# Keys and outputs of a gated-linear-attention mixer: transposes by TensorE or by DMA

### Which function is being tuned?

```python
def gated_linear_attention(q, k, v, log_a):
    ...
    q_e = qc * jnp.exp(b)
    k_e = kc * jnp.exp(-b)
    k_s = kc * jnp.exp(b_last - b)
    att = jnp.where(causal, jnp.einsum('bnhid,bnhjd->bnhij', q_e, k_e), 0.0)
    o_intra = jnp.einsum('bnhij,bnhjv->bnhiv', att, vc)
    inc = jnp.einsum('bnhjd,bnhjv->bnhdv', k_s, vc)
    ...
    o = o_intra + jnp.einsum('bnhid,bnhdv->bnhiv', q_e, states)
...
        o_b = rms_norm(o_b.astype(x.dtype), b_out_norm_w[layer]).reshape(bsz, t, B_V_WIDTH)
        o_b = o_b * jax.nn.silu(b_gate)
        y_b = jnp.einsum('bte,ed->btd', o_b, w_b_proj[layer])
        merged = jax.nn.sigmoid(m_a) * y_a + jax.nn.sigmoid(m_b) * y_b
        x = x + jnp.einsum('btd,de->bte', merged, w_out[layer])
    return rms_norm(x, final_norm_w)
```

### What does the change do?

In all groups but the first the keys are transposed by a DMA from KE to KTOK, issued from SP once KE is written and the last group's state products are done. In the groups 1 to 6 the outputs are transposed by a DMA into a new tile OBT, two buffers, and VectorE reads them there. KTOK's order becomes head, block. On SP the queue's order is changed to make room for the new issues. On VectorE the final scaling of a group's second block (`c_fin(n0 - 1)`) goes behind `qe` and `ke` of the next group.

```diff
+        OBT = [sb("obt%d" % i, [128, 8, 128], BF16) for i in range(2)]
...
-        KTOK = r1b[:, 2, 1024:2048].rearrange("p (b h d) -> p b h d", b=2, h=4)
+        KTOK = r1b[:, 2, 1024:2048].rearrange("p (h b d) -> p h b d", h=4, b=2)
...
@@ TensorE, inc(n, pair)
                 if pair == 0:
-                    e.wait_ge(s["a_kT"], n // 2 + 1)
+                    if n < 2:
+                        e.wait_ge(s["a_kT"], 1)
+                    else:
+                        e.wait_ge(s["dkT"], 16 * (n // 2))
...
-                    m = e.matmul(pk4[:, hh * 256:(hh + 1) * 256], lhsT=KTOK[:, n % 2, h, :],
+                    m = e.matmul(pk4[:, hh * 256:(hh + 1) * 256], lhsT=KTOK[:, h, n % 2, :],
...
@@ TensorE, order of a group
                 att(n0)
-                kT(g)
+                if g == 0:
+                    kT(g)
                 GB(2 * g)
...
-                obT(n0)
+                if g == 0 or not nxt:
+                    obT(n0)
                 if nxt:
                     V(n0 + 2)
                     V(n0 + 3)
                 if g:
                     OUT(n0 - 2)
-                obT(n1)
+                if g == 0 or not nxt:
+                    obT(n1)
...
@@ VectorE, obT(n)
-                e.wait_ge(s["p_ob"], n + 1)
+                if g == 0 or g == NG - 1:
+                    e.wait_ge(s["p_ob"], (0 if g == 0 else 2) + b + 1)
+                else:
+                    e.wait_ge(s["dob%d" % b], 16 * g)
...
-                t2 = tp8.rearrange("p (h t) i -> p h t i", t=2)
+                t2 = (tp8 if g == 0 or g == NG - 1 else OBT[b][:]).rearrange("p (h t) i -> p h t i", t=2)
...
@@ VectorE, order of a group
-                if g and nxt:
-                    c_fin(n0 - 1)
                 if nxt:
                     qe(g + 1)
                     ke(g + 1)
+                if g and nxt:
+                    c_fin(n0 - 1)
...
@@ SP
+            def kT(g):
+                e.wait_ge(s["v_ke"], g + 1)
+                e.wait_ge(s["p_inc"], 4 * g)
+                e.dma_start_transpose(out=KTOK.rearrange("p h b d -> p (h b) d"), in_=KE.rearrange("p h t -> p (h t)")
+                                      ).then_inc(s["dkT"], 16)
+
+            def obT(n):
+                b = n % 2
+                e.wait_ge(s["v_ob"], n + 1)
+                if n >= 4:
+                    e.wait_ge(s["v_obT"], n - 1)
+                e.dma_start_transpose(out=OBT[b][:], in_=OB[b]).then_inc(s["dob%d" % b], 16)
...
             for g in range(NG):
+                by_dma = 0 < g < NG - 1
+                if g:
+                    kT(g)
+                if g > 1:
+                    c_store(2 * g - 3)
+                    c_load(2 * g - 2)
                 if g == 0:
                     y_store(2 * NG - 2)
                     y_load(0)
+                else:
+                    y_load(2 * g)
+                if by_dma:
+                    obT(2 * g)
+                if g > 1:
+                    c_load(2 * g - 1)
+                if g == 0:
                     y_store(2 * NG - 1)
                     y_load(1)
                 else:
-                    y_load(2 * g)
                     y_load(2 * g + 1)
+                if by_dma:
+                    obT(2 * g + 1)
                 if g + 4 < NG:
                     h_reload(g + 4)
                 if g:
                     c_store(2 * g - 2)
-                    c_load(2 * g)
-                    c_store(2 * g - 1)
-                    c_load(2 * g + 1)
+            c_load(NBLK - 2)
+            c_store(NBLK - 3)
+            c_load(NBLK - 1)
             c_store(NBLK - 2)
```

More of the change, by code:

```diff
@@ L29 @@
 SEM_NAMES = (
-    "dx0 dx1 dx2 dconst dpos0 dpos1 dnw dgup dlate dlow dkv dtab dcs0 dcs1 dsw dswk dhs0 dhs1 dhs2 dhs3 dh0 dh1 dh2 dh3 "
+    "dx0 dx1 dx2 dconst dpos0 dpos1 dnw dgup dlate dlow dkv dtab dcs0 dcs1 dsw dswk dkT dob0 dob1 dhs0 dhs1 dhs2 dhs3 dh0 dh1 dh2 dh3 "
     "dys0 dys1 dyl0 dyl1 dxb0 dxb1 dst0 dst1 "
@@ L801, in ke @@
                     e.wait_ge(s["p_att"], 2 * g)
-                    e.wait_ge(s["p_kT"], g)
+                    if g == 1:
+                        e.wait_ge(s["p_kT"], 1)
+                    else:
+                        e.wait_ge(s["dkT"], 16 * (g - 1))
                 t0 = (g % 2) * 256
@@ L1140, in kT @@
                 e.wait_ge(s["p_kT"], g + 1)
-                if g > 0:
-                    e.wait_ge(s["p_inc"], 4 * g)
-                e.activation(out=KTOK.rearrange("p b h d -> p (b h) d"), in_=tp8, func=AF.Copy).then_inc(s["a_kT"], 1)
+                e.activation(out=KTOK.rearrange("p h b d -> p b h d"), in_=tp8.rearrange("p (b h) d -> p b h d", b=2), func=AF.Copy
+                             ).then_inc(s["a_kT"], 1)
             def sq_o(n):
```

### Where does the old version spend its time?

How to read it: one execution, slowest core, us unless ns; L and a number is a source line. 1 busy time by engine, 2 the same in 40 slices (tenths; PEclk the granted TensorE clock), 3 DMA queues, 4 the chain that set the end, 5 groups by cost and what they waited for, 6 DMA issues and landing times.

```text
span 749.7 us, 16453 instructions; the slowest of 8 cores (745.0 to 749.7 us)
## 1 busy us (share of the span) xinstructions
PE 688.5 (92%) x6320; PEld 549.6 (73%) x6320; DVE 419.2 (56%) x682; ACT 273.6 (36%) x419; POOL 197.2 (26%) x200
## 2 busy tenths in 40 slices
PE   0728799999999999999999999999999999999993
PEld 0516588888888888876978858678587785877961
DVE  4545657676768675654544475264644645544453
ACT  2232343434343434245422453414533236322321
POOL 3024202222222221230151422405215042160420
PEclk9969899999999999999999999999999999999998
DMA  8999923338733233299983113121040220402113
GB/s 198 196 185 248 182 72 86 106 92 181 166 97 92 73 96 97 75 188 171 183 177 74 34 52 100 43 85 56 30 128 15 57 72 15 127 15 81 48 46 137
DMA packets 33195, 78.29 MB, mean 104 GB/s; under 512 B 4475, under 2 KB 7163, under 8 KB 33118
## 3 DMA queue, kind: packets, MB, share of 16 engines
q1 hardware_dynamic: 22142, 55.54, 24.3%
q0 software_dynamic: 10976, 21.69, 18.6%
HBM read 71.91 MB, written 17.56 MB: 119 GB/s over the span
## 4 chain that ended last, share of the span: by engine, by line
PE 82%; DVE 6%; issue 4%; DMA 3%; ACT 1%; POOL 1%; SPq 1%; DVEq 0%; POOLq 0%; ACTq 0%
PE bigB L260 28%; PE bigA L260 27%; PE bigA L270 7%; PE bigB L270 6%; PE ps L311 2%; DMA r<-r 2%; PE pk L323 2%; PE tp L334 1%; DMA ws<-pos 1%; PE ps L464 1%; PE pk L478 1%; PE tp L487 1%; PE ps L466 1%; PE tp L278 1%; DVE r L694 1%
## 5 line engine op out<-in xcount | busy, mean ns | idle before, releaser
L260 PE MATMUL bigB<-hR,ws 128*128 128x256 bf16 x1568 | 184.0, 277 | 0.1
L260 PE MATMUL bigA<-hR,ws 128*128 128x256 bf16 x1504 | 176.0, 276 | 4.7 <-DMA ws<-w_units 3.1
L260 PEld LDWEIGHTS bigB<-hR,ws 128*128 128x128 bf16 x1568 | 153.9, 99 | 22.5 <-issue 2.4
L260 PEld LDWEIGHTS bigA<-hR,ws 128*128 128x128 bf16 x1504 | 147.5, 99 | 26.4 <-issue 6.7
L1085 ACT ACTIVATE ra<-ps 128x1024 bf16<-128x1024 f32 x60 | 61.4, 1023 | 80.6 <-PE ps L311 80.6
L1320 POOL TENSOR_TENSOR ra<-r 128x256 bf16<-128x256 f32 x64 | 49.2, 797 | 150.0 <-DMA r<-r 150.0
L260 PE MATMUL bigA<-GR,ws 128*128 128x256 bf16 x544 | 62.2, 273 | 2.7 <-DVE r L794 1.0
L260 PEld LDWEIGHTS bigA<-GR,ws 128*128 128x128 bf16 x544 | 52.6, 98 | 10.0 <-issue 3.9
L260 PE MATMUL bigB<-GR,ws 128*128 128x256 bf16 x480 | 54.8, 272 | 0.9 <-DVE r L794 0.6
L260 PEld LDWEIGHTS bigB<-GR,ws 128*128 128x128 bf16 x480 | 46.6, 98 | 7.0 <-issue 1.4
L1351 POOL TENSOR_TENSOR wkv<-cs,ys 128x1024 bf16<-128x1024 f32 x15 | 32.7, 2178 | 68.7 <-DVE cs L857 68.7
(11 more groups left out here) (170 smaller groups left out, 1026.3 us busy)
## 6 DMA issues: line engine op xcount, KB each, us to landing
ws<-w_units POOLq DMA_DIRECT2D x18, 1024.0 KB, 17.7
x<-x SPq DMA_DIRECT2D x27, 512.0 KB, 4.3
r<-r SPq DMA_DIRECT2D x64, 128.0 KB, 2.3
out<-x SPq DMA_DIRECT2D x15, 512.0 KB, 4.4
hscr<-hR SPq DMA_DIRECT2D x8, 512.0 KB, 2.8
yscr<-ys SPq DMA_DIRECT2D x16, 256.0 KB, 2.8
hR<-hscr SPq DMA_DIRECT2D x8, 512.0 KB, 3.9
ys<-yscr SPq DMA_DIRECT2D x16, 256.0 KB, 2.7
```

The costliest lines, as they stand in the source:

```text
L260: m = e.matmul(p[:, c * 256:(c + 1) * 256], lhsT=w[:, k, c * 128:(c + 1) * 128], rhs=src[:, k, :], start=(k == 0), stop=(k == 7))
```

### What were the times without the change?

| | |
|---|---|
| median of 3 runs | 748.61 us (747.74 to 749.77) |
| the profiled execution: time, span | 751.25 us, 749.7 us |
| busy, share of the span | PE 92%, PEld 73%, DVE 56%, ACT 36%, POOL 26% |
| chain that ended last | PE 82%, DVE 6%, issue 4%, DMA 3% |
| granted TensorE clock, mean of the core | 0.977 |

### Did it help?

The edit saved 1.0% of the run time.

The changed kernel takes 740.92 us (740.52 to 741.32) against 748.83 us (747.74 to 749.77) for the kernel before, four executions each: a ratio of 0.9895, with a 95% interval of 0.9878 to 0.9912.

What follows compares the result with a forecast made beforehand. The prediction took TensorE to bound the second half of the kernel. From 748.6 us it took 8.5 for transposes and 1.5 for the move, giving 738.6, then allowed some 2 us: 740.5 us, range 738 to 752.

Steps and rivals of the forecast that it cites:

- The term of the transposes: TensorE, second half: seven key and twelve output groups of eight transposes go, 0.45 us each, 8.5 us saved.
- whatever is taken off it there shortens the run, unless it must wait for what replaces it: Second half: TensorE, nine tenths or more busy in nearly every slice, walks its list in order; removed work saves time.
- The term of the move: Final scaling put behind q and k: removes a product's 0.98 us wait on the q scaling, 1.5 us at most overall.
- The landing of the keys: Key DMA between k scaling and first state product: 5.4 us, twice a plain transfer's 2.7, just fits in 6.5 us.
- The allowance of 2 us: Some 2 us added to the forecast time for late transposes.
- The other side: Keys landing in 9 us: TensorE waits 2.5 us in seven groups, 17.5 against 10 saved, about 756 us; slower: chance 0.20.

### Why was the prediction right?

It forecast 740.5 us and the kernel takes 740.92 (748.83 before). The sign, the size and the main mechanism held; the way the sum was put together did not hold in each part.

**Main cause: TensorE's list got shorter, and VectorE's order let it use that.** TensorE, whose waits in the second pass of the kernel before add up to 3.8 of 369.41 us, lost 19 groups of eight transposes. Alone, with the final scaling left at its old place, the transposes by DMA shorten the second pass from 369.41 to 364.85 us, by 4.56. The move alone shortens it to 367.56, by 1.85. Both together give 360.21, by 9.20. So 2.79 us of the gain belong to neither part but to the pair: with the transposes gone and the scaling at its old place, TensorE reaches the bank that the q scaling still holds too early in six groups. These waits, 3.7 us in all, and 0.15 us lost behind each of them make up the 4.64 us that the move is worth there; in the kernel before only two such waits stood, 0.63 and 0.98 us.

**The term of the transposes: right in TensorE's time, too large in what it yields.** The prediction read 0.45 us for a group of eight from the trace before and took 8.5 us for nineteen. With the scaling moved, in both kernels, the DMA transposes are worth 367.56 - 360.21 = 7.35 us. The keys give 0.44 to 0.51 us in each of seven groups. The outputs give about 0.89 us in each of four groups, but 0.44 and 0.16 in groups 2 and 4, where a product now waits 0.52 and 0.80 us for VectorE's residual add to free a bank. The step "whatever is taken off it there shortens the run, unless it must wait for what replaces it" fails here: it waited for work that nothing replaced and that had been only just on time, for in the kernel before the same two products start 0.15 and 0.14 us behind the end of that add.

**The term of the move: mis-sized.** It was priced at 1.5 us at most, from the waits that the trace before showed (0.63 and 0.98 us, 1.61 in all). It is worth 1.85 us alone, and 364.85 - 360.21 = 4.64 us behind the DMA transposes. The waits of before could not show those that a faster TensorE would meet.

**The landing of the keys: guessed too long in six of seven groups, with the right verdict.** No row priced a transposing DMA; 5.4 us was the estimate, twice a plain transfer, against room for 6.5. By the rows it named, 7.54 us between k scaling and state product, less 0.45 and 0.98, the room was 6.1; after the change it is 6.4. The transfer takes 3.1 us from issue to landing for the keys' 256 KB (median) and 2.8 for the outputs, and lands 3.2 us ahead of the product that needs it. In group 1 it takes 4.4 to 5.2 us over the cores, near the guess, and 1.1 us is left at the least. The Trainium skill, "DMA: Bandwidth & Descriptors", section "Latency and other measured facts", gives an effective 261 GB/s for a transposing DMA with a non-contiguous middle dimension. That would be an estimate of 1.0 us for 256 KB, without any fixed time of a transfer; the 3.1 us that the trace shows from issue to landing are three times that.

**The allowance of 2 us stood for the wrong thing.** It was set aside for late transposes, and none was late. So it is luck that the forecast came within half a microsecond. What the transposes yield was put 1.15 us too high, the move alone 0.35 us too low, and the allowance took 2 us off. In the second pass the sum before the allowance, 10.0 us, is nearer to the 9.20 measured than the 8.1 after it. The whole time fell by 7.9 us, with an interval (6.6 to 9.1) that nearly reaches the 9.2. What lies outside the first and last instruction of the slowest core was 1.5 us in the profiled execution before and 2.5 after; why, the runs leave open.

**The other side was real, and underpriced.** Keys landing 9 us after the k scaling were said to cost 2.5 us of wait in each of seven groups, 756 us in all. With the key DMA held back until the next dense product had ended, the product waited until 9.0 us after the scaling, 2.4 to 2.9 us in each of the seven groups, as priced. But the kernel took 768.12 us. What the price left out is TensorE's clock: all eight cores waited 16.9 to 17.6 us in all, yet the second pass grew by 19.5 us on the core whose granted clock fell at one of the seven waits, and by 27.7 on one where it fell at six. Behind one of these waits the granted clock was 0.54 over 3 us, near the lower of its two levels (1.2 of 2.4 GHz), and the dense product there took 4.92 us instead of 3.66.

### What carries over to other kernels?

When work is taken off the engine that bounds a kernel, look at everything that hands it a buffer and ask by how little each was on time: a wait that is not in the trace may be tenths of a microsecond away (here a bank came free 0.14 us before the product that needs it), and here the relief without the reordering of another engine was worth 4.6 us, with it 7.4. A transposing DMA is a good exchange for transposes on a full TensorE when some 6 us lie between the producer and the first use, as here, and a poor one when it comes late: a late landing cost its wait of 2.4 to 2.9 us, and in 33 of 56 cases another 1.6 to 2.0 us by a slower clock behind it. Where a program has a part that the change doesn't touch, compare the touched part by its own two ends in the trace; differences of 2 us between kernels were plain there.

### What did the runs show of the hardware that was not expected?

The multiplication of the outputs into the gates took 0.74 us a piece when it read them from PSUM and 1.37 us on average from SBUF. The timeline before (us, two pieces, with the two GpSimd updates of the state beside them):

```profile
623.42 1.90 POOL L1340 TENSOR_TENSOR S_b<-S_f,dec 128x1024 bf16<-128x1024 f32 x1 [1.89 <-DVE S_f L832]
624.27 1.40 DVE L848 SCALAR_TENSOR_TENSOR GR<-tp,cst_sb,GR 128x512 bf16<-128x512 bf16 x2
625.28 1.90 POOL L1341 TENSOR_TENSOR S_f<-S_f,dec 128x1024 f32<-128x1024 f32 x1
```

and after, for a first block and for a second block, where GpSimd has no state update to do:

```profile
615.17 1.90 POOL L1355 TENSOR_TENSOR S_b<-S_f,dec 128x1024 bf16<-128x1024 f32 x1 [1.89 <-DVE S_f L844]
616.02 3.91 DVE L863 SCALAR_TENSOR_TENSOR GR<-obt,cst_sb,GR 128x512 bf16<-128x512 bf16 x2
617.03 2.35 POOL L1356 TENSOR_TENSOR S_f<-S_f,dec 128x1024 f32<-128x1024 f32 x1
...
628.13 1.41 DVE L863 SCALAR_TENSOR_TENSOR GR<-obt,cst_sb,GR 128x512 bf16<-128x512 bf16 x2
```

With both operands in SBUF the same two pieces took 3.91 us beside GpSimd and 1.41 without it, and GpSimd's second update 2.35 us instead of 1.90; with one operand in PSUM neither slowed. By the Trainium skill, "SBUF — State Buffer", section "SBUF: two separate sides", VectorE and GpSimd share a pair of ports as an exclusive lock, which a VectorE operation with two SBUF inputs takes against a GpSimd operation that reads SBUF; the trace agrees, in 3.91 against 1.41 us. It cost no time: after the slow multiplications VectorE still sat idle, waiting for TensorE, before its next residual add, for 4.79 us in groups 2, 4 and 6 and for 0.30 us in groups 1, 3 and 5.

The other one is the clock. With the keys held back, a wait of 2.42 us in an otherwise full stretch was followed by a granted clock of 0.54, while in another group of the same core a wait of 2.40 us was followed by no fall, the dense product behind it taking 3.65 us, and by none behind the longest, 2.85 us. Over the eight cores the clock fell at 33 of 56 such waits, at one of seven on one core and at six of seven on three. What tells the two apart was not tried.
